# The last gate projection of a two-layer trunk as seven half-size products

## What was changed

The gate projection of layer 2 is done as seven products P1 to P7 over half the tokens, half the contraction and half the columns, in the order 1, 2, 5, 6, 3, 7, 4. For this:

- The transposed tokens are kept in fp32 in `y32` (`x_keep`), and split from there; sums and differences of them are made in place by VectorE (`last_less`), then split (`last_left`).
- Sums of weight blocks are made by transfers that add into a buffer in SBUF, issued by GpSimd; the blocks are split as before (`last_high`, `last_low`).
- Products of one group are left in PSUM; ScalarE and VectorE copy and subtract between banks (`last_b_copy`, `last_s5_copy`, `last_c_make`, `last_d_make`).
- The embedding product goes to another place in SBUF; the last tiles are no longer cut into halves.
- The third and fourth sets of transposes stand between the first products on TensorE.

```diff
+LAST_ORDER = (1, 2, 5, 6, 3, 7, 4)
+LAST_SUMS = (5, 6, 3, 7)
+LAST_LEFTS = (4, 5, 6, 3, 7)
+LAST_TILES = ((0, 0), (0, 1), (1, 0), (1, 1), (1, 2), (1, 3), (0, 2), (0, 3))
...
@@ sync @@
+            if l:
+                sp.dma_start(raw7[:, BX], slots[last_row(B12)]).then_inc(out_v_in[0], 16)
...
+        load(S_GATE[1] + 1)
+        sp.wait_ge(lo_ready, 2 * S_GATE[1] + 2)
+        sp.dma_start(raw7[:, BZ], slots[last_row(B22)]).then_inc(out_x_in, 16)
+        sp.wait_ge(lo_ready, 2 * S_GATE[1] + 4)
+        sp.dma_start(raw7[:, BY], slots[last_row(B12)]).then_inc(out_z_in, 16)
...
@@ gpsimd @@
         pre(9)
+        pool.wait_ge(out_v_in[0], 32 + 16)
+        pool.dma_start(raw7[:, BX], slots[last_row(B11)], accum_op=ALU.add).then_inc(out_s5_in, 16)
...
         pre(11)
+        pool.wait_ge(w7_lo_ready, 2 * END + 2)
+        pool.dma_start(raw7[:, BX], slots[last_row(B22)], accum_op=ALU.add).then_inc(out_s5_in, 16)
+        pool.wait_ge(out_z_in, 96 + 16)
+        pool.wait_ge(out_s5_in, 64 + 32)
+        pool.dma_start(raw7[:, BY], slots[last_row(B22)], accum_op=ALU.add).then_inc(out_s7_in[0], 16)
+        pool.wait_ge(w7_lo_ready, 2 * END + 4)
+        pool.dma_start(raw7[:, BX], slots[last_row(B21)], accum_op=ALU.add).then_inc(out_s5_in, 16)
...
@@ scalar @@
+        def last_high(p):
...
+            for half in range(2):
+                c = slice(half * SLOT // 2, (half + 1) * SLOT // 2)
+                act.activation(w7_hi[:, last_ring(i), c], raw7[:, last_source(p), c],
+                               ACT.Copy).then_inc(w7_hi_ready, 1)
...
+        def last_steps():
+            ple_copy(1, 0, 0)
+            ple_copy(1, 0, 1)
+            x_keep(0)
+            last_x_high(0)
+            ple_copy(1, 1, 0)
+            ple_copy(1, 1, 1)
+            ple_norm(1, 2)
+            hi(S_GATE[1] + 1)
+            ple_copy(1, 0, 2)
+            ple_copy(1, 0, 3)
+            x_keep(1)
+            last_x_high(1)
+            ple_norm(1, 3)
+            ple_copy(1, 1, 2)
+            ple_copy(1, 1, 3)
+            last_high(5)
+            last_b_copy(0)
+            x_keep(2)
+            last_b_copy(1)
+            x_keep(3)
+            last_left(4)
+            last_left(5)
+            last_tanh(0)
+            last_left(6)
+            last_tanh(1)
+            last_high(6)
+            last_high(3)
+            last_left(3)
+            last_s5_copy(0)
+            last_s5_copy(1)
+            last_left(7)
+            last_high(7)
+            last_tanh(2)
+            last_tanh(3)
+            last_high(4)
+            for k in range(4, 8):
+                last_tanh(k)
...
@@ vector @@
+        def last_less(p):
+
+            dve.wait_ge(y32_odd, 16 + 2 * TILES)
...
+            if p == 5:
+                dve.tensor_tensor(x2, x2, y2, ALU.subtract).then_inc(out_sum, 1)
...
+        def last_c_make(tp):
+            dve.wait_ge(out_s5_copied, 4 + tp + 1)
+            dve.wait_ge(prod_done, 2 * END + last_done_count(6, tp))
+            dve.tensor_tensor(c_of(tp)[:, :], s5[:, tp], b_of(tp)[:, :], ALU.subtract).then_inc(out_c_made, 1)
...
+        def last_steps():
+            last_x_low(0)
+            residual(1, 2)
+            residual(1, 3)
+            lo(S_GATE[1] + 1)
+            last_x_low(1)
+            normalise(10, 2, g_ple_odd)
+            last_low(5)
+            normalise(11, 3, g_ple_odd)
+            last_less(5)
+            last_left(4)
+            last_left(5)
+            last_less(6)
+            last_gate(0)
+            last_left(6)
+            last_low(6)
+            last_low(3)
+            last_less(3)
+            last_left(3)
+            last_gate(1)
+            last_less(7)
+            last_c_make(0)
+            last_left(7)
+            last_c_make(1)
+            last_low(7)
+            last_gate(2)
+            last_gate(3)
+            last_low(4)
+            last_d_make(0)
+            last_d_make(1)
+            for k in range(4, 8):
+                last_gate(k)
...
@@ tensor @@
-        def last_tile(s, q):
...
+        def last_product(p, tp):
+
+            i = LAST_ORDER.index(p)
+            if p in (1, 2):
+                pe.wait_ge(xlo_ready, 8 + 2 * tp + p)
+            elif tp == 0:
+                pe.wait_ge(y_ready, 2 * len(OUT_LEFTS) + LAST_LEFTS.index(p) + 1)
+            if p == 1:
+                pe.wait_ge(act_freed, A_PLE[1] + PLE_ORDER.index((1, tp)) + 1)
+            if p == 5:
+                pe.wait_ge(y32_odd, 16 + 2 * TILES)
+            if p in (2, 6):
+                pe.wait_ge(out_b_copied, 4 + tp + 1)
+            if p in (3, 7):
+                pe.wait_ge(out_c_made, 4 + tp + 1)
+            if p == 4:
+                pe.wait_ge(out_d_made, 4 + tp + 1)
...
+            for k in range(4):
...
+                pe.matmul(dst[:, :], left_hi, w7_hi[:, r, c], start=(first and k == 0), stop=False,
+                          skip_group_check=True)
+                pe.matmul(dst[:, :], left_hi, w7_lo[:, r, c], start=False, stop=False, skip_group_check=True)
+                done = pe.matmul(dst[:, :], left_lo, w7_hi[:, r, c], start=False, stop=(k == 3),
+                                 skip_group_check=True)
+            done.then_inc(prod_done, 1)
...
-                if (nb, t) == (1, 3):
+                if (nb, t) == (1, 3) and not l:
                     pe.wait_ge(dve_freed, V_OUT[l] + 8)
                     transpose_x(l, 2)
+
+            if l:
+                for p in LAST_ORDER:
+                    for tp in range(2):
+                        last_product(p, tp)
+                        if (p, tp) == (1, 0):
+                            pe.wait_ge(dve_freed, V_OUT[1] + 8)
+                            transpose_x(1, 2)
+                        if (p, tp) == (2, 0):
+                            transpose_x(1, 3)
+                return
```

More of the change, by code:

```diff
@@ L80 @@
               4: ((1, 1), (1, 5), (1, 7)), 5: ((0, 4),), 6: ((0, 7),)}
+LAST_ORDER = (1, 2, 5, 6, 3, 7, 4)
+LAST_SUMS = (5, 6, 3, 7)
+LAST_LEFTS = (4, 5, 6, 3, 7)
+LAST_PLACE = {1: 1, 2: 2, 5: 3, 6: 4, 3: 5, 7: 6, 4: 0}
+LAST_TILES = ((0, 0), (0, 1), (1, 0), (1, 1), (1, 2), (1, 3), (0, 2), (0, 3))
 LEFTS_OF = (OUT_LEFTS, ODD_LEFTS)
@@ L286, in trunk @@
     left5, = region(SCALED_AT, ("left5", [P, 2, 4, 2 * P], F32))
-    ple = [region(L_AT + at * KB, (f"ple{t}", [P, D], F32))[0] for t, at in enumerate((12, 20, 40, 48))]
+    ple_of = [[region(at, (f"ple{l}_{t}", [P, D], F32))[0] for t, at in enumerate(places)] for l, places in enumerate(
+        ([L_AT + at * KB for at in (12, 20, 40, 48)], [Y_AT + at * KB for at in (16, 20, 24, 28)]))]
     g_pre, = region(L_AT + 8 * KB, ("g_pre", [P, D], F32))
@@ L490, in out_raw, with last_row, last_raw, last_source @@
                 7: x[:, :, second], 4: y[:, :, second], 5: x[:, :, second] if l else left5[:, h]}[p]
+    def last_row(blk):
+        return TAIL_ROWS + S_GATE[1] + {B11: 0, B21: 1, B12: 2, B22: 3}[blk]
+    def last_raw(p):
+        x, y = y32[:, 0:4], y32[:, 4:8]
+        first, second = slice(0, 2 * P), slice(2 * P, SEQ)
+        return {5: x[:, :, second], 6: x[:, :, first], 3: y[:, :, first], 7: x[:, :, second],
+                4: y[:, :, second]}[p]
+    def last_source(p):
+        return {5: BX, 6: BX, 4: BX, 3: BZ, 7: BY}[p]
+    def last_ring(i):
+        return (i + 1) % RING
+    def last_done_count(p, tp):
+        return 2 * LAST_ORDER.index(p) + tp + 1
+    def last_ring_free(eng, i):
+        if i == 2:
+            eng.wait_ge(product_ready, N_PLE[1] + 8)
+        else:
+            eng.wait_ge(prod_done, 2 * END + 2 * (i - RING) + 2)
     def mix_bank(g):
@@ L645, in _ @@
         out_fill(1)
[L646 to L657, removed]
+        load(S_GATE[1] + 1)
[3 more added lines that the diff above has]
+        sp.dma_start(raw7[:, BY], slots[last_row(B12)]).then_inc(out_z_in, 16)
+        for k, (nb, t) in enumerate(LAST_TILES):
+            c = slice(nb * SEQ, (nb + 1) * SEQ)
+            sp.wait_ge(gated_ready, 8 + k + 1)
+            sp.dma_start(out[t * P:(t + 1) * P, c], h[:, t, c]).then_inc(stored, 16)
+        sp.wait_ge(stored, 16 * 2 * TILES)
     @block.gpsimd
@@ L1121, in ple_copy @@
             act.wait_ge(product_ready, N_PLE[l] + PLE_ORDER.index((nb, t)) + 1)
-            act.activation(ple[t][:, nb * SEQ:(nb + 1) * SEQ], bank[t][:, :], ACT.Copy).then_inc(act_freed, 1)
+            act.activation(ple_of[l][t][:, nb * SEQ:(nb + 1) * SEQ], bank[t][:, :], ACT.Copy).then_inc(act_freed, 1)
         def out_b_copy(l, tp):
@@ L1142, in out_square, with last_x_high, x_keep @@
             square_any(b[:, :], sums[:, 32 + 8 * l + column:33 + 8 * l + column], post_sum)
+        def last_x_high(t):
+            for q, p in enumerate((1, 2)):
+                act.wait_ge(y32_odd, 16 + 2 * t + q + 1)
+                act.activation(l_hi[:, LAST_PLACE[p], :, t * P:(t + 1) * P],
+                               y32[:, 4 * q:4 * q + 4, t * P:(t + 1) * P], ACT.Copy).then_inc(xhi_ready, 1)
```

(137 more changed lines are left out.)

## What the kernel has to compute

```python
def rmsnorm(x, g):
    xf = x.astype(jnp.float32)
    y = xf * lax.rsqrt(jnp.mean(xf * xf, axis=-1, keepdims=True) + EPS)
    return (y * g.astype(jnp.float32)).astype(x.dtype)
...
    for i in range(DEPTH):
...
            y = mlstm_mixer(xn, odd_w_in[j], odd_b_if[j], odd_mh_g[j], odd_w_out[j])
        h = h + rmsnorm(y, post_g[i])
        gate = jax.nn.sigmoid(rmsnorm(h, ple_g[i]) @ w_ple_gate[i])
        h = h + gate * (p[i] @ w_ple[i])
    return h
```

## Baseline

| what | value |
|---|---|
| profiled execution, time | 959.52 us |
| profiled execution, span | 957.8 us |
| TensorE matmul busy | 949.5 us (99%) |
| VectorE busy | 698.2 us (73%) |
| ScalarE busy | 544.7 us (57%) |
| chain that ended last | TensorE 96%, DMA 1%, VectorE 1% |
| granted TensorE clock of the core | 0.997 |

### Profiler output for the unedited kernel

One profiled execution on the slowest core, in us unless ns is written; L12 is line 12 of the kernel. 1 busy time (PEld: TensorE's weight loads), 2 busy tenths in 40 slices (PEclk: granted clock), 3 DMA queues, 4 the chain that ended last, 5 costly groups with the idle time before them and its releaser, 6 DMA issues.

```text
span 957.8 us, 11955 instructions
## 1 busy us (share of the span) xinstructions
PE 949.5 (99%) x4402; PEld 785.9 (82%) x4402; DVE 698.2 (73%) x887; ACT 544.7 (57%) x858; POOL 114.6 (12%) x151
## 2 busy tenths in 40 slices
PE   8999999999999999999999999999999999999998
PEld 7888888888877888887888888888888888888887
DVE  6757787787788768848796856775577579886862
ACT  6454555544465566636576556565655676764741
POOL 2011100101000102305000101010101010111400
PEclk9999999999999999999999999999999999999999
DMA  9655948559487893754968565574739378588221
GB/s 340 210 144 164 234 164 217 154 154 229 167 183 225 246 220 122 248 142 113 286 202 218 137 171 154 154 181 127 195 112 231 129 176 252 161 195 241 88 78 55
DMA packets 27563, 172.92 MB, mean 181 GB/s; under 512 B 3441, under 2 KB 3825, under 8 KB 8562
## 3 DMA queue, kind: packets, MB, share of 16 engines
q0 software_dynamic: 8640, 62.92, 34.0%
q1 hardware_dynamic: 18866, 109.25, 29.8%
HBM read 167.96 MB, written 4.19 MB: 180 GB/s over the span
## 4 chain that ended last, share of the span: by engine, by line
PE 96%; DMA 1%; DVE 1%; issue 0%; ACT 0%; POOL 0%; DVEq 0%; ACTq 0%
PE bank L2444 18%; PE bank L2447 18%; PE bank L2446 18%; PE bank L2479 5%; PE bank L2482 5%; PE bank L2481 5%; PE bank L2350 4%; PE bank L2352 4%; PE bank L2351 4%; PE bank L2503 2%; PE bank L2504 2%; PE bank L2505 2%; PE bank L2724 1%; DMA raw<-in_slots 1%; PE bank L2728 1%; PE bank L2706 1%
## 5 line engine op out<-in xcount | busy, mean ns | idle before, releaser
L1582 DVE TENSOR_TENSOR w_lo<-raw,w_hi 128x1024 fp32r<-128x1024 f32 x258 | 304.5, 1221 | 158.1 <-ACT w_hi L901 154.2
L901 ACT ACTIVATE w_hi<-raw 128x1024 fp32r<-128x1024 f32 x258 | 258.8, 1054 | 125.9 <-DMA raw<-in_slots 70.1
L2444 PE MATMUL bank<-w_hi,l_hi 128*128 128x512 f32 x784 | 316.9, 404 | 0.1
L2447 PE MATMUL bank<-w_hi,l_lo 128*128 128x512 f32 x784 | 306.3, 391 | 0.0
L2446 PE MATMUL bank<-w_lo,l_hi 128*128 128x512 f32 x784 | 306.0, 390 | 0.0
L2444 PEld LDWEIGHTS bank<-w_hi,l_hi 128*128 128x128 f32 x784 | 147.7, 188 | 33.1 <-DVE s L1700 2.7
L2447 PEld LDWEIGHTS bank<-w_hi,l_lo 128*128 128x128 f32 x784 | 147.4, 188 | 31.5
L2446 PEld LDWEIGHTS bank<-w_lo,l_hi 128*128 128x128 f32 x784 | 147.6, 188 | 30.3 <-issue 1.0
L696 POOL DMA_DIRECT2D raw<-in_slots x44 | 39.2, 970 | 455.1 <-DVE w_lo L1582 428.7
L2479 PE MATMUL bank<-w_hi,l_hi 128*128 128x512 f32 x224 | 89.5, 399 | 0.0
L2482 PE MATMUL bank<-w_hi,l_lo 128*128 128x512 f32 x224 | 87.3, 390 | 0.0
(11 more groups left out here) (245 smaller groups left out, 1204.8 us busy)
## 6 DMA issues: line engine op xcount, KB each, us to landing
raw<-in_slots SPq DMA_DIRECT2D x88, 1024.0 KB, 6.9
raw<-in_slots POOLq DMA_DIRECT2D x60, 1024.0 KB, 9.1
h<-in_x SPq DMA_DIRECT2D x8, 512.0 KB, 7.6
out<-h SPq DMA_DIRECT2D x4, 512.0 KB, 8.6
h<-out SPq DMA_DIRECT2D x4, 512.0 KB, 5.3
out<-h SPq DMA_DIRECT2D x7, 256.0 KB, 2.0
raw<-in_slots SPq DMA_DIRECT2D x2, 512.0 KB, 6.4
p_sb<-in_p SPq DMA_DIRECT2D x2, 512.0 KB, 6.8
```

The lines of the kernel that those rows point to most:

```text
L901: act.activation(w7_hi[:, ring(g), c], raw7[:, source(u, p), c], ACT.Copy).then_inc(w7_hi_ready, 1)
L1582: dve.tensor_tensor(w7_lo[:, ring(g), c], raw7[:, source(*STEPS[g]), c], w7_hi[:, ring(g), c].bitcast(F32), ALU.subtract).then_inc(w7_lo_r ...
L2444: pe.matmul(dst[:, :], left_hi, w7_hi[:, r, c], start=(first and k == 0), stop=False, skip_group_check=True)
L2447: done = pe.matmul(dst[:, :], left_lo, w7_hi[:, r, c], start=False, stop=(k == 3), skip_group_check=True)
```

## A guess before measuring

TensorE was taken to bound the kernel: last transposes 921.0, VectorE's chain to 940.1, six groups to 956.6, closing chain to a span of 960.9, plus 1.7 makes 962.6. Predicted 962.5 us, range 957.5 to 966.0.

## Timing with the edit

New time over old: 1.0061, so slower.

The kernel after the change takes 965.29 us (median of four runs, 964.96 to 965.88) against 959.55 us before: ratio 1.0061, 95% interval 1.0049 to 1.0073. It is slower by 5.7 us, and the span grew by 5.9 us, from 957.8 to 963.7.

A forecast was written before the change was run, and what follows sets the result against it.

The forecast's parts named there:

- The step that TensorE sets the end and that 5.5 us of its matmuls go: Gate projection: TensorE bounds the kernel to the last gate tile; fourteen groups instead of sixteen, 38.5 us instead of 44.0.
- The step that ScalarE, by the order of its program, delays the embedding copies: Before the last transposes end: ScalarE's weight-slot split and token work come first, 2.5 us of delay, 918.5 to 921.0.
- The step that counted VectorE's operations in program order up to the PSUM difference: Before product 3: 18.1 us of VectorE operations after 1 us of copying, to 940.1; TensorE stands about 5 us.
- Nothing was charged to the transfers that add weight blocks: Weight-block sums: the forecast put the added work on ScalarE and VectorE and had no term for these transfers.
- The six groups of products 3, 7 and 4: TensorE's matmuls after the wait for VectorE: 16.5 us, from 940.1 to 956.6.
- The closing chain from the last tanh to the end: End of the kernel: 3.55 us before; full-width instead of half-width tanh and VectorE passes add 0.7, span 960.9.
- The other side: Gate projection: if TensorE never waits for VectorE's longer chain, span 953.0, time 954.7 us; chance of faster 0.14.

## Review

### Why the prediction was right, and where it was too low

**The main cause.** The kernel became 5.7 us slower because TensorE now waits for VectorE, and loses more by it than the 5.5 us of the two groups of twelve matmuls that it saves. Between the last transposed tokens and the PSUM difference that releases product 3 (the order is 1, 2, 5, 6, 3, 7, 4), VectorE needs 18.7 us for operations one after another, 1.13 of them idle; TensorE has 13.6 us of matmuls for that stretch. So it waits 1.6 and 4.0 us, and the granted clock falls with the longer wait, which costs 1.7 us more: 7.3 us together. A later start (2.7 us) and a longer closing chain (1.0) come on top. With the PSUM differences moved two operations forward in VectorE's program, and nothing else changed, the kernel took 962.33 us instead of 965.29; with VectorE's low parts cut to 1/32 of their columns it took 959.36 us, the time of before.

**The account.** From the second PSUM difference of the output projection, which stands ahead of the whole stage, to the end, before took 73.24 us and after 79.02, 5.8 us more:

| term | us | read from |
|---|---|---|
| the gate projection starts later on TensorE | +2.7 | 908.39 before, 911.22 after, less the 0.12 by which the program reaches the stage later |
| two groups of matmuls fewer | -5.5 | 2 x 2.75 |
| wait ahead of product 5 | +1.6 | wait that ends at 925.70 |
| wait ahead of product 3 | +4.0 | wait that ends at 940.82 |
| first group of product 3 at the lower clock | +1.7 | 4.41 - 2.72 |
| longer closing chain, from the last tanh to the end | +1.0 | 4.58 - 3.55 |
| sum | 5.5 | of 5.8 |

**What was right.**
- The step that TensorE sets the end and that 5.5 us of its matmuls go. The fourteen groups take 2.7 us each wherever TensorE neither waits nor runs at the lower clock; and when VectorE's passes were cut down, so that TensorE waited less, the time fell by 5.9 us with the same matmuls.
- The step that ScalarE, by the order of its program, delays the embedding copies, put at 2.5 us with the last transposes ending at 921.0. They end at 921.1. With the embedding copies put ahead of the split of the next weight slot, the first product started 1.7 us earlier and the kernel took 963.83 us, 1.5 less. That the 2.5 us fit is in part luck: the rest of the delay stands in two waits (0.59 and 0.17 us) for VectorE's residual operations, which the prediction didn't name. Just ahead of these, VectorE had waited 1.00 us for ScalarE's split of the tokens.
- The step that counted VectorE's operations in program order up to the PSUM difference: 18.1 us and an end at 940.1, 5 us of waiting. It ended at 940.72, and TensorE waited 1.6 + 4.0 us. The 0.6 us that the count lacked are less than the 1.13 us for which VectorE waited for ScalarE's high part of an operand. The page "VectorE: DVE Perf Modes" of the Trainium skill gives (N + 151)/0.96 ns for an fp32 `tensor_tensor` add of N columns in its section on the TRN2 errata, an estimate of 1.224 us for 1024 columns; the subtracting passes of this trace agree, with 1.220.
- Nothing was charged to the transfers that add weight blocks. With all four left out, the wait ahead of product 3 stayed at 3.95 us. The stage became 0.26 us shorter, and by as much the first group of product 3, at the lower clock, was shorter (4.15 us instead of 4.41).

**What was wrong.** The prediction was 962.5 us, 2.8 too low, inside its range of 957.5 to 966.0.
- The six groups of products 3, 7 and 4, which follow the wait, were put at 16.5 us, all at the full clock. The granted clock was 0.50 for most of the first one, and it took 4.41 us instead of 2.72. With the wait filled by 14 matmuls whose results nobody reads, the clock stayed at 1.00 and the stage was 1.6 us shorter. This is the largest part of the miss.
- The closing chain from the last tanh to the end was put at 0.7 us more and grew by 1.0.
- The rest is the 0.6 us on VectorE's chain, and gaps of about 0.1 us where TensorE starts again (the PSUM difference ended at 940.72, product 3 started at 940.82).

**The other side.** The prediction priced the case that TensorE never waits at 954.7 us. Even with VectorE's low parts cut to 1/32 of their columns, the kernel took 959.36: 0.56 and 1.25 us of waiting, the later start and the longer closing chain stayed. Some 15 us of VectorE's work were gone, but its stretch up to the PSUM difference shrank only from 18.7 to 14.9 us, because VectorE now waited 5.4 us in it for ScalarE's high parts. So the change was not only short of VectorE's time; ScalarE and the orders on both engines cost as well. The better orders (PSUM differences first, embedding copies first) were not tried together, so how far the change goes with them stays open.

### What to carry to other kernels

Fewer matmuls pay only if the engines that feed them can deliver their operands in the shorter time. Before trading matmuls for splits, sums and differences, add up the operations of each feeding engine between the last input and each signal that TensorE waits for, in program order, and set the sum against TensorE's work over the same stretch; VectorE's busy share over the kernel (73% before) doesn't show it. Where two engines feed in turn, as ScalarE's high parts and VectorE's low parts do, shortening one may uncover the other. And put the operation that releases TensorE ahead of those that nobody waits for yet: two moved operations were worth 3 us here.

### What the runs showed of the hardware that was not expected

A wait of TensorE costs more than its own length if the clock falls with it. After 3.95 us without matmuls the granted clock went to 0.50 (1.2 GHz); three matmuls later they followed each other at 0.42 us instead of 0.23, 1.7 us in all. The same wait of 3.95 us stands in two other runs, and the clock fell in both: with the embedding copies first 0.3 us after the matmuls had begun again (1.7 us lost), with the adding transfers left out before they began (1.4 us lost). After waits of 1.45 and 1.62 us in the same kernel, and of 1.35 and 1.14 us with the PSUM differences first, it stayed at 1.00. The page "TensorE: Matmul & The Clock Gate" of the Trainium skill, in the section "What's actually happening", has the array's clock at 1.2 GHz when idle and 2.4 GHz when busy and knows no level between; the windows here agree, with 0.50 and 1.00. With 14 unread matmuls in the gap (3.33 us of 4.1), a wait of 0.78 us was left and the clock stayed up.
